# Sparse attention: one round of the top-k selection per step from the first to the sixteenth step, in place of two per step up to the ninth

## The diff under test

The same 14 rounds for each mask are spread in another way over the steps. Tile 3 has 11 rounds behind it when step 0 begins, before and after. Before: steps 0 and 1 finish tile 3 with two rounds and one, and steps 2 to 8 do two rounds of tile 4 each. After: steps 0 to 2 do one round of tile 3 each, step 3 does two of tile 4, and steps 4 to 15 one each; the mask of tile 3 is finished in step 2 in place of 1, and that of tile 4 in step 15 in place of 8.

```diff
             def between(n):
-                if n < 2:
-                    top_k(3, (11, 13)[n], (13, ROUNDS)[n])
-                elif n < 9:
-                    top_k(4, 2 * n - 4, 2 * n - 2)
+                if n < 3:
+                    top_k(3, 11 + n, 12 + n)
+                elif n < 16:
+                    top_k(4, n - 2 if n > 3 else 0, n - 1)
```

## What the kernel has to compute

```python
def dsa_attention(q, k, v, qi, ki, wi, rel_bias, n_keep):      # n_keep = 128
    def block(args):
        s = jnp.einsum('bqhd,bkd->bqhk', qib, ki).astype(jnp.float32) * (IDX_DIM ** -0.5)
        score = jnp.einsum('bqhk,bqh->bqk', jax.nn.relu(s), wib.astype(jnp.float32))
        causal = kpos[None, :] <= qpos[:, None]
        score = jnp.where(causal[None], jnp.where(is_meta[None, None, :], jnp.inf, score), -jnp.inf)
        _, idx = lax.top_k(score, n_keep)
        ...
        logits = jnp.einsum('bqhd,bqkhd->bqhk', qb, ksel).astype(jnp.float32) * (A_HEAD_DIM ** -0.5)
        logits = logits + bias.astype(jnp.float32)
        logits = jnp.where((rel >= 0)[:, :, None, :], logits, -jnp.inf)
        p = jax.nn.softmax(logits, axis=-1).astype(v.dtype)
        return jnp.einsum('bqhk,bqkhd->bqhd', p, vsel)
```

## Baseline

| | before |
|---|---|
| median of 3 runs | 2402.27 us (2402.02 to 2406.78) |
| span of the profiled execution | 2403.0 us |
| TensorE matmul busy (PE) | 2362.9 us, 98% |
| VectorE busy (DVE) | 1096.6 us, 46% |
| ScalarE busy (ACT) | 851.5 us, 35% |
| GpSimd busy (POOL) | 918.7 us, 38% |
| mean granted TensorE clock | 0.998 |
| 142 to 160 us: PE busy, DVE busy | 16.14, 15.07 us of 18 |
| 160 to 186 us: PE busy, DVE busy | 25.96, 21.80 us of 26 |
| 186 to 216 us: PE busy, DVE busy | 27.85, 13.50 us of 30 |
| 216 to 250 us: PE busy, DVE busy | 33.41, 17.03 us of 34 |

### Profiler output for the unedited kernel

How to read it: one execution, slowest core, us unless ns; L and a number is a source line. 1 busy time by engine, 2 the same in 40 slices (tenths; PEclk the granted TensorE clock), 3 DMA queues, 4 the chain that set the end, 5 groups by cost and what they waited for, 6 DMA issues and landing times.

```text
span 2403.0 us, 37842 instructions
## 1 busy us (share of the span) xinstructions
PE 2362.9 (98%) x15330; PEld 2074.3 (86%) x15330; DVE 1096.6 (46%) x1672; ACT 851.5 (35%) x1314; POOL 918.7 (38%) x382
## 2 busy tenths in 40 slices
PE   7999999999999999999999999999999999999999
PEld 7898889999999999998988888776667888888887
DVE  4884343573442533545644425343474337422222
ACT  4334424432222334454322224443464334322222
POOL 4321224344444442223444444422224545444443
PEclk9999999999999999999999999999999999999999
DMA  4221212222222331111232232321212332322232
GB/s 173 71 71 36 73 60 91 82 94 88 88 88 88 105 106 58 53 52 56 88 105 88 89 104 89 106 71 53 88 53 91 120 105 105 104 88 96 96 105 87
DMA packets 33419, 208.08 MB, mean 87 GB/s; under 512 B 3706, under 2 KB 6420, under 8 KB 9240
## 3 DMA queue, kind: packets, MB, share of 16 engines
q1 hardware_dynamic: 29552, 202.00, 24.6%
q10 hardware_dynamic: 3752, 4.41, 0.6%
HBM read 204.27 MB, written 2.12 MB: 86 GB/s over the span
## 4 chain that ended last, share of the span: by engine, by line
issue 60%; POOL 23%; PE 16%; POOLq 1%; DMA 0%; ACT 0%; DVE 0%; SPq 0%; DVEq 0%; ACTq 0%
POOL wl L2480 23%; PE ps L392 14%; PE ps L345 1%; PE ps L327 1%; POOLq L2479 0%; POOLq L2484 0%; DMA raw<-in_w_all 0%; ACT L430 0%; ACT wh L430 0%; PE ps L488 0%; DVE X L463 0%; SPq L2447 0%; DVEq L463 0%; ACTq L429 0%
## 5 line engine op out<-in xcount | busy, mean ns | idle before, releaser
L2480 POOL TENSOR_TENSOR wl<-raw,wh 128x1024 fp32r<-128x1024 f32 x376 | 918.4, 2447 | 1467.7 <-ACT wh L430 1467.5
L430 ACT ACTIVATE wh<-raw 128x1024 fp32r<-128x1024 f32 x376 | 395.1, 1054 | 751.7 <-PE ps L392 500.8
L392 PE MATMUL ps<-Hh,wl 128*128 128x264 f32 (+2 forms) x1736 | 480.6, 325 | 0.0
L392 PE MATMUL ps<-Hl,wh 128*128 128x264 f32 (+2 forms) x1736 | 480.6, 325 | 0.0
L392 PE MATMUL ps<-Hh,wh 128*128 128x264 f32 (+2 forms) x1736 | 480.5, 325 | 0.0
L392 PEld LDWEIGHTS ps<-Hh,wh 128*128 128x128 f32 x1736 | 291.7, 188 | 28.5 <-issue 0.2
L392 PEld LDWEIGHTS ps<-Hh,wl 128*128 128x128 f32 x1736 | 291.1, 188 | 28.1
L392 PEld LDWEIGHTS ps<-Hl,wh 128*128 128x128 f32 x1736 | 291.1, 188 | 27.2
L345 PE MATMUL ps<-Hh,wh 128*128 128x264 f32 (+1 forms) x1056 | 278.9, 328 | 9.1 <-DVE arena L364 8.1
L345 PE MATMUL ps<-Hh,wl 128*128 128x264 f32 (+1 forms) x1056 | 257.1, 307 | 0.0
L345 PE MATMUL ps<-Hl,wh 128*128 128x264 f32 (+1 forms) x1056 | 256.8, 307 | 0.0
(11 more groups left out here) (252 smaller groups left out, 2812.8 us busy)
## 6 DMA issues: line engine op xcount, KB each, us to landing
raw<-in_w_all SPq DMA_DIRECT2D x188, 1024.0 KB, 4.8
X<-in_xT SPq DMA_DIRECT2D x4, 528.0 KB, 9.6
arena<-scratch ACTq DMA_DIRECT2D x2, 1024.0 KB
arena<-in_extra ACTq DMA_DIRECT2D x2, 528.0 KB
out<-X SPq DMA_DIRECT2D x1, 1024.0 KB, 4.3
out<-X SPq DMA_DIRECT2D x4, 256.0 KB, 2.0
arena<-in_extra ACTq DMA_DIRECT2D x2, 264.0 KB
cst<-in_consts SPq DMA_DIRECT2D x1, 448.0 KB, 11.3
```

The source lines that it names most:

```text
L392: mm = pe.matmul(ps[:, 2 * j + h + bank, 0:c1 - c0], w[:, j, k, :], moving(x, blk, c0, c1), start=(at == 0 and part == 0), stop=(at == len ...
L430: act.activation(wh[:, j], raw[:, j // 2, :, P * (j % 2):P * (j % 2) + P], ACT.Copy).then_inc(hi_split, 1)
L2480: pool.tensor_tensor(wl[:, j], raw[:, j // 2, :, P * (j % 2):P * (j % 2) + P], wh[:, j].bitcast(F32), ALU.subtract).then_inc(split_ready[j ...
```

## Measured

Run time stayed within half a per cent, down by 0.2%.

The kernel after takes 2399.33 us (median of 22 runs, 2398.19 to 2403.05), the kernel before 2404.18 us (22 runs, 2401.54 to 2409.42; the three runs shown above are among them). The ratio is 0.998, with a 95% interval of 0.9974 to 0.9987: about 5 us faster, 3 to 6 by the interval. The times of either kernel fall into clusters (before, nine runs from 2401.54 to 2402.63 us, the others from 2403.85 up; after, thirteen from 2398.19 to 2399.42 us and nine from 2400.85 to 2403.05). The medians lie 4.85 us apart, but the lowest times only 3.35.

A forecast was written before the change was run, and what follows sets the result against it. TensorE was taken to bound the kernel, busy for 98% of the span, held in the attention stretch only by late evacuations. Gains 2.15 + 1.5 + 0.85 + 0.2 - 0.5 = 4.2 us gave 2398.1 us, range 2395.5 to 2402.0.

The forecast's parts named there:

- The gap of 2.15 us in step 8: TensorE's wait at 189.54: L911 would start near 184.3, before GpSimd's split, and the whole 2.15 us would go.
- The low clock behind it: Slow stretch behind step 8's gap, matmul pairs 0.44 us apart against 0.24: would go with the gap, about 1.5 us.
- The gap of 1.06 us at 155.06: TensorE's wait there would lose about 0.85 us, since step 2 gets one shorter round in place of two long ones.
- that of 0.80 us at 146.52: TensorE's wait there would lose only 0.2 us, because the evacuation cannot start before its unit is done.
- the second term: The 0.85 us to be gained from the gap of 1.06 us at 155.06.
- the loss at the end: Step 15 gains a round and the mask, 2.0 us for 1.4 of idle time, delaying step 16 by about 0.5.
- The way to the other side: In a later step L911 moves into a GpSimd split: two-microsecond gap, low clock, step 16's delay; about 2404.5 us; slower 0.05.
- TensorE, nearly full behind the attention: Behind the attention stretch TensorE is nearly full, so the 4.2 us gain should reach the end: 2398.1 us.

The follow-up runs named there:

- the three experiments that were timed repeatedly: Kernel before, step 8 alone made light: 2400.96 us; kernel before, one GpSimd split held back: 2402.1 us; kernel after, one round moved to step 8: 2402.87 us.
- the six traces: One profiled execution each of the kernel before, the kernel after and the four follow-up kernels.

## Review

### Why the prediction was right

**The main cause.** Before the change, two rounds of the top-k selection and the making of the mask in step 8 delayed VectorE's scaling L911 until GpSimd's weight split was running (185.96 to 188.34 us). L911 then took 2.39 us in place of 0.63, and the evacuation L364 behind it, which empties the PSUM banks of the woven projection, came late. TensorE stood for 2.15 us, and its granted clock fell from the upper level (2.4 GHz) to the lower one (1.2 GHz) for some 3 us behind the gap. Timeline of VectorE before, and the window of the low clock before (the stretch, the busy time of PE, PEld, DVE, ACT and POOL, the granted clock 0.50, the DMA share and GB/s):

```profile
188.69 0.69 DVE L364 TENSOR_TENSOR arena<-ps,Yf 128x528 f32<-128x528 f32 x1
```

```profile
190.13:193.21 3.08, 3.08 (x17) 3.08 (x15) 0.98 (x5) 1.12 (x4) 0.00 (x0) 0.50 0.72 298
```

The change leaves one round in step 8, so that the scaling is done before the split begins. The interval from the scores of step 9 to those of step 10 shows what that is worth: 9.65 us before; 6.36 us when nothing but the split was held back until the scaling was done, with VectorE's work unchanged; 5.70 us when step 8 alone was made light; 5.70 us after the change. So of the 3.95 us that the interval lost, 3.29 were the collision and what hung on it, and 0.66 the plain surplus of work. And one round put back into step 8 of the kernel after made it 9.51 us, but 5.85 us with the split held back.

The Trainium skill, "SBUF — State Buffer", section "Who interferes with whom", says that a tensor_scalar on VectorE can take a pair of SBUF ports that GpSimd also uses, that a VectorE instruction with two SBUF inputs contends with a GpSimd instruction that reads SBUF, and that whoever comes second waits until the other is through. The traces agree. The scaling is two instructions. Before the change the split began ahead of both; the first took 2.12 us, ended 0.16 us behind the split, and the second took 0.35. With one round put back, the first had begun 0.05 us ahead of the split and took 0.36 us; it was the second that took 2.45 us and ended 0.16 us behind the split.

**Step by step.** The prediction said 2398.1 us, in a range of 2395.5 to 2402.0, from 4.2 us of gain. The measured time is 2399.33 us and the gain 5.00 us in the attention stretch (from the scores of step 0 to the projection behind the first rotation), 4.85 us by the medians. The times of before themselves came out 1.9 us above those that the prediction started from (median 2404.18 against 2402.27), which is why the gain could be more than forecast and the time still above it. So the total came close to its forecast in part by luck: the gain and the time of before were both off, to opposite sides. At a ratio of 0.998 the result stands on the very border between "faster by over 0.2%" and "within 0.2%", to which the prediction gave 0.37 and 0.58.

- The gap of 2.15 us in step 8 would go, since VectorE's scaling would start ahead of GpSimd's split: it did (it started at 182.94, the split at 184.52).
- The low clock behind it would go too, about 1.5 us: it did. Holding the split back took 3.29 us off the interval and 1.76 us off the gap (2.15 to 0.39); the 1.53 left are put down to the clock. Gap and clock together were put at 3.65 us and measured 3.95. Of the missing 0.30, 0.17 lie between the scores of step 9 and the first projection matmul (3.65 us before, 1.33 after, so 2.32 in place of 2.15), and 0.13 behind it.
- The gap of 1.06 us at 155.06 would shrink by 0.85, that of 0.80 us at 146.52 by 0.2. The lead of the kernel after (how much earlier TensorE reaches the same matmuls) grew by 0.24 us in step 1. It grew by 0.89 us in step 3, where the second gap was, and by 0.16 us in step 5, where TensorE's projection had started a little late before: the second term was right for its own gap and 0.2 too small for the stretch up to step 6.
- The step of the prediction that was wrong in size is the loss at the end: the last round and the mask in step 15 would cost 0.5 us. The scores of step 17 did come 0.5 us late (4.42 us behind those of step 16, against 3.90), but the next interval was shorter (4.38 against 4.73 us). The kernel before had a wait of TensorE of 0.54 us in step 17 anyway; after, it was 0.44 us in step 16 and 0.19 in step 17, so that the wait was moved more than added. From step 16 to the rotation only 0.20 us were lost. With one round put back into step 8, and so the mask made in step 14, the interval was 3.91 and the next 4.72, as before.
- The way to the other side, that an added round pushes L911 into a split in a later step, did not happen: at step 12 the scaling of 400 columns ended at 207.28 and the split began at 207.78. That is half a microsecond of room. What the prediction did not have are new meetings in early steps: in step 1 the scaling and in step 3 the operation L1114 fell into a split (1.46 and 2.17 us), and in step 4 the scaling ended only 0.15 us ahead of one (162.90, against 163.05). TensorE did not wait for any of them.
- That TensorE, nearly full behind the attention, would carry the gain to the end holds in the main, but not to the microsecond. The medians fell by 4.85 us, the lowest times by 3.35. In the one profiled pair the lead was still 5.1 us near 1575 us, and 1.9 us at 1680 us: there the two traces lost different amounts to the low clock.

What stays open: why the low clock between 1575 and 1662 us falls differently from run to run, whether the change has a share in it, and so how much of the 5.00 us the whole kernel keeps. No run here isolates that. The totals of the three experiments that were timed repeatedly all have intervals that reach 1, so that what each part is worth is shown in the timeline of TensorE and not in the totals.

### What to carry to other kernels

Two engines that both work from SBUF can make a small delay dear: one round of 1.5 us, put back into step 8, cost 3.8 us there, since it decided whether an instruction began ahead of a GpSimd instruction or behind its start. So look in the timeline for one instruction that takes several times what the same form takes elsewhere, and for what GpSimd was doing then; moving either of them is enough, and work that nobody waits for goes into steps in which the engine waits anyway.

A gap of TensorE is to be priced with what its clock does behind it: 1.5 us behind the gap of 2.15 us here, nothing behind the gaps of 0.39 to 1.06 us. Where a phase is judged by less than the scatter of the total (here 5 us of 2400), compare the same pair of events in both traces.

### What the runs showed of the hardware

In these traces MAX8 and MATCH_REPLACE8 were not held up by a GpSimd split, but a TENSOR_TENSOR on two SBUF tensors and TENSOR_SCALAR were. Timeline of VectorE after, steps 1 and 3, with the splits at 146.40 to 148.79 and 154.08 to 156.47 us:

```profile
146.73 0.54 DVE L1119 MATCH_REPLACE8 arena<-arena 128x384 f32<-128x384 f32 x1
147.30 0.15 DVE L907 RECIPROCAL Yf<-Yf 16x2 f32<-16x2 f32 x1
147.49 1.46 DVE L911 TENSOR_SCALAR arena<-arena,Yf 16x16 f32<-16x16 f32 x2
...
154.45 2.17 DVE L1114 TENSOR_TENSOR arena<-arena,Yf 128x128 f32<-128x128 f32 x1
156.66 0.69 DVE L1117 MAX8 arena<-arena 128x8 f32<-128x512 f32 x1
```

The replacement took its 0.54 us inside the split; the scaling of 16 columns took 1.46 us where the one of step 2 took 0.36, and the cap L1114 2.17 us where before, with no split running, it took 0.28. Both ended about 0.15 us behind the split. The change itself made these two collisions, and ended one in step 1, where the mask operation L1122 on 384 columns had taken 1.44 us (0.36 after). No wait of TensorE followed either of the two: another reason to ask who waits before counting a slow instruction.

TensorE's clock: in four of the six traces the wait of step 8 was 0.39 us or absent, and the granted clock stayed at 1.00 (2.4 GHz); in the other two it was 2.15 and 2.01 us, and the clock fell to 0.50 (1.2 GHz) behind it, for 3.08 us in both (190.13 to 193.21 and 187.65 to 190.73). Gaps of 0.80 and 1.06 us in steps 1 and 3 had no such fall behind them. But near 1640 us the clock also fell with no gap at all: behind or shortly behind a run of matmuls from only 4 partitions, which the profile counts as busy. That is no cause shown: behind the same run at 1573.42 us the kernel after kept the upper level, where the kernel before fell to the lower one (1582.7 to 1586.1 us). Timeline of TensorE after:

```profile
1636.39 3.69 PE L1914 MATMUL ps<-arena 4*128 4x512 f32 x8
1639.93 1.64 PE L692 MATMUL ps<-cst,arena 4*128 4x4 f32 x8
1641.49 0.80 PE L345 MATMUL ps<-Hh,wh 128*128 128x512 f32 x1
...
1647.03 0.39 PE L345 MATMUL ps<-Hl,wh 128*128 128x512 f32 x1
```
